# Token sums moved between the Fourier gatings, and low parts one to a block, in a two-layer mixer kernel

## The edit

The second and third token sums (five VectorE operations, the second now computed from the third) are made in the Fourier stage after the butterflies of group 2, their high parts by ScalarE within group 2, their low parts after the butterflies of group 3, and the first sum before the last gating; the fourth sum and the remaining low parts follow that gating. P6 waits for both low parts, P7 for none. In the last pair P5 comes ahead of P2. In the merge, the low parts of the next branch's input are made one to a block ahead of blocks 2 to 5 (before: four ahead of block 5), and in the last branch the low part of a merged channel ahead of each block from 2 on (before: four within block 7 and four behind it; now two behind it).

```diff
--- before.py
+++ after.py
@@ -87,7 +87,8 @@
         if p:
             order += [("P3", p - 1), ("P4", p - 1)]
         if p < PAIRS:
-            order += [(name, p) for name in ("P6", "P7", "P2", "P5")]
+            last = ("P5", "P2") if p + 1 == PAIRS else ("P2", "P5")
+            order += [(name, p) for name in ("P6", "P7") + last]
     return order
 
 
@@ -549,13 +550,12 @@
                     else:
                         pe.wait_ge(tile_free[0], uses_of[0])
                         pe.wait_ge(tile_free[1], uses_of[1])
-                        pe.wait_ge(t_lo, l * 4 + 1)
+                        pe.wait_ge(t_lo, l * 4 + 2)
                 if name == "P7":
                     if p:
                         pe.wait_ge(s_sum, sum_at(l, "C12", p - 1))
                     else:
                         pe.wait_ge(tile_free[2], uses_of[2])
-                        pe.wait_ge(t_lo, l * 4 + 2)
                 if name == "P2":
                     pe.wait_ge(s_snap, snap_at(l, "P1", p))
                 if name == "P5":
@@ -1389,6 +1389,10 @@
                                    .rearrange("p (a b) -> p a b", a=2), ACT.Copy).then_inc(c_ri_s, 1)
                 act.wait_ge(c_mm, g1 * 5 + 5)
                 act.activation(c_ri[:, CTX, :], ps[:, 7, 0:256], ACT.Copy).then_inc(c_ri_s, 1)
+                if g == 2:
+                    act.wait_ge(t_sum, l * 4 + 2)
+                    act.activation(t3_hi[:, :, :], t3_f[:, :, :], ACT.Copy).then_inc(t_hi, 1)
+                    act.activation(t2_hi[:, :, :], t2_f[:, :, :], ACT.Copy).then_inc(t_hi, 1)
                 if g >= 2:
                     act.wait_ge(c_done, g1 - 1)
 
@@ -1454,15 +1458,9 @@
                         if (i, t) == (0, 2):
                             act.wait_ge(cond_in, 16 * (l + 1))
                             act.activation(cond_s[:, :, :], cond_b[:, :, :], ACT.Sigmoid).then_inc(cond_sig, 1)
-                        if (i, t) == (1, 0):
-                            act.wait_ge(t_sum, l * 3 + 1)
-                            act.activation(t2_hi[:, :, :], t2_f[:, :, :], ACT.Copy).then_inc(t_hi, 1)
-                        if (i, t) == (1, 1):
-                            act.wait_ge(t_sum, l * 3 + 2)
-                            act.activation(t3_hi[:, :, :], t3_f[:, :, :], ACT.Copy).then_inc(t_hi, 1)
                     act.drain()
                     act.sem_inc(g_ready, 1)
-                act.wait_ge(t_sum, l * 3 + 3)
+                act.wait_ge(t_sum, l * 4 + 4)
                 act.activation(h_hi[:, 0:4, HALF:T], t1_f[:, :, :], ACT.Copy).then_inc(t_hi, 1)
                 for i in range(2):
                     store(i)
@@ -1972,42 +1970,55 @@
                 dve.wait_ge(c_zs_s, g1 + 1)
                 dve.tensor_tensor(c_u[g][:, :], c_u[g][:, :], z_sz[:, g % 2, :], ALU.mult).then_inc(c_done, 1)
 
-            def split_y(l, order):
-                for k in range(HEADS):
+            def split_y(l, order, ks=range(HEADS)):
+                for k in ks:
                     dve.wait_ge(y_hi_s, l * 12 + (4 * order + k + 1))
                     dve.tensor_tensor(y_los[order][:, k, :], c_u[k][:, :], y_his[order][:, k, :].bitcast(F32),
                                       ALU.subtract).then_inc(y_lo_s, 1)
 
-            def token_sums(l):
-
-                hi = lambda k, c: h_hi[:, k:k + 4, c:c + HALF].bitcast(F32)
-                lo = lambda k, c: h_lo[:, k:k + 4, c:c + HALF].bitcast(F32)
+            token_hi = lambda k, c: h_hi[:, k:k + 4, c:c + HALF].bitcast(F32)
+            token_lo = lambda k, c: h_lo[:, k:k + 4, c:c + HALF].bitcast(F32)
+
+            def third_and_second(l):
+
                 dve.wait_ge(y_out, 16 * (l * 8 + 8))
-                dve.wait_ge(c_fin, (l + 1) * HEADS * 3)
-                dve.tensor_tensor(part3[:, :, :], hi(0, HALF), hi(0, 0), ALU.subtract)
-                dve.tensor_tensor(t3_f[:, :, :], lo(0, HALF), lo(0, 0), ALU.subtract)
-                dve.drain()
-                dve.tensor_tensor(t1_f[:, :, :], part3[:, :, :], t3_f[:, :, :], ALU.add)
-                dve.drain()
-                dve.tensor_tensor(t2_f[:, :, :], hi(4, HALF), t1_f[:, :, :], ALU.subtract)
-                dve.drain()
-                dve.tensor_tensor(t2_f[:, :, :], t2_f[:, :, :], lo(4, HALF), ALU.add).then_inc(t_sum, 1)
-                dve.tensor_tensor(part3[:, :, :], hi(4, HALF), hi(0, HALF), ALU.subtract)
-                dve.tensor_tensor(t3_f[:, :, :], lo(4, HALF), lo(0, HALF), ALU.subtract)
+                dve.tensor_tensor(part3[:, :, :], token_hi(4, HALF), token_hi(0, HALF), ALU.subtract)
+                dve.tensor_tensor(t3_f[:, :, :], token_lo(4, HALF), token_lo(0, HALF), ALU.subtract)
                 dve.drain()
                 dve.tensor_tensor(t3_f[:, :, :], part3[:, :, :], t3_f[:, :, :], ALU.add).then_inc(t_sum, 1)
-                dve.tensor_tensor(t4_f[:, :, :], hi(4, 0), t2_f[:, :, :], ALU.subtract)
-                dve.drain()
-                dve.tensor_tensor(t4_f[:, :, :], t4_f[:, :, :], lo(4, 0), ALU.add).then_inc(t_sum, 1)
-                low = ((t2_lo, t2_f, t2_hi), (t3_lo, t3_f, t3_hi))
-                for i, (dst, whole, top) in enumerate(low):
+                dve.drain()
+                dve.tensor_tensor(t2_f[:, :, :], token_hi(0, 0), t3_f[:, :, :], ALU.add)
+                dve.drain()
+                dve.tensor_tensor(t2_f[:, :, :], t2_f[:, :, :], token_lo(0, 0), ALU.add).then_inc(t_sum, 1)
+
+            def third_and_second_low(l):
+
+                for i, (dst, whole, top) in enumerate(((t3_lo, t3_f, t3_hi), (t2_lo, t2_f, t2_hi))):
                     dve.wait_ge(t_hi, l * 4 + i + 1)
                     dve.tensor_tensor(dst[:, :, :], whole[:, :, :], top[:, :, :].bitcast(F32),
                                       ALU.subtract).then_inc(t_lo, 1)
-                dve.wait_ge(t_hi, l * 4 + 3)
-                dve.tensor_tensor(h_lo[:, 0:4, HALF:T], t1_f[:, :, :], hi(0, HALF), ALU.subtract).then_inc(t_lo, 1)
+
+            def first_sum(l):
+
+                dve.wait_ge(c_fin, (l + 1) * HEADS * 3)
+                dve.tensor_tensor(t1_f[:, :, :], token_hi(0, HALF), token_hi(0, 0), ALU.subtract)
+                dve.drain()
+                dve.tensor_tensor(t1_f[:, :, :], t1_f[:, :, :], token_lo(0, HALF), ALU.add)
+                dve.drain()
+                dve.tensor_tensor(t1_f[:, :, :], t1_f[:, :, :], token_lo(0, 0), ALU.subtract).then_inc(t_sum, 1)
+
+            def fourth_and_lows(l):
+
+                dve.drain()
+                dve.tensor_tensor(t4_f[:, :, :], token_hi(4, 0), t2_hi[:, :, :].bitcast(F32), ALU.subtract)
+                dve.drain()
+                dve.tensor_tensor(t4_f[:, :, :], t4_f[:, :, :], t2_lo[:, :, :].bitcast(F32), ALU.subtract)
+                dve.drain()
+                dve.tensor_tensor(t4_f[:, :, :], t4_f[:, :, :], token_lo(4, 0), ALU.add).then_inc(t_sum, 1)
                 dve.wait_ge(cond_sig, l + 1)
                 dve.tensor_tensor(cond_b[:, :, :], cond_b[:, :, :], cond_s[:, :, :], ALU.mult).then_inc(cond_silu, 1)
+                dve.wait_ge(t_hi, l * 4 + 3)
+                dve.tensor_tensor(h_lo[:, 0:4, HALF:T], t1_f[:, :, :], token_hi(0, HALF), ALU.subtract).then_inc(t_lo, 1)
                 dve.wait_ge(t_hi, l * 4 + 4)
                 dve.tensor_tensor(t4_lo[:, :, :], t4_f[:, :, :], t4_hi[:, :, :].bitcast(F32),
                                   ALU.subtract).then_inc(t_lo, 1)
@@ -2101,8 +2112,10 @@
                     for i in range(2):
                         dve.wait_ge(g_stored[i], pair_stored(l, PAIRS - 1 + i))
                 for j in range(KD):
-                    if j == 5 and order + 1 < len(BRANCHES):
-                        split_y(l, order + 1)
+                    if 2 <= j < 6 and order + 1 < len(BRANCHES):
+                        split_y(l, order + 1, (j - 2,))
+                    if order == len(BRANCHES) - 1 and j >= 2:
+                        merged_low(l, j - 2)
                     n = order * KD + j
                     dve.wait_ge(g_in[j], 16 * (l * len(BRANCHES) + order + 1))
                     for t in range(NT):
@@ -2111,10 +2124,6 @@
                         dst = m_p[:, t, :] if order else merged[:, j, cols_of(t)]
                         dve.tensor_tensor(dst, seen(l, name, t), g_ring[:, j, cols_of(t)],
                                           ALU.mult).then_inc(free(l, name, t), 1)
-                        if order == len(BRANCHES) - 1 and j == KD - 1:
-                            merged_low(l, t)
-                    if order == len(BRANCHES) - 1 and j == KD - 1:
-                        merged_low(l, 3)
                     dve.drain()
                     if order:
                         dve.tensor_tensor(merged[:, j, :], merged[:, j, :], m_p[:, :, :].rearrange("p a b -> p (a b)"),
@@ -2148,15 +2157,20 @@
                 for g in range(HEADS):
                     if g + 1 < HEADS:
                         butterflies(l, g + 1)
+                    if g == 1:
```

(10 more changed lines are left out.)

## The program it belongs to

```python
h = rms_norm(x, norm_g) * (1.0 + scale[:, None, :]) + shift[:, None, :]
qa, ffa, fba, ia, za, qb, kb, vb, zb, uc, zc, gts = jnp.split(h @ w_in, split_idx, axis=-1)
...                      # y_a: gated recurrence, y_b: differential attention
y_c = fourier_mix(uc) * jax.nn.silu(zc)
g = jax.nn.sigmoid(gts).reshape(B, T, N_BRANCH, D_MODEL)
merged = (g[:, :, 0] * (y_a @ w_br_a) + g[:, :, 1] * (y_b @ w_br_b)
          + g[:, :, 2] * (y_c @ w_br_c))
x_new = x + gate[:, None, :] * (merged @ w_out)
```

## The kernel as it stood

| what | value |
|---|---|
| median of 3 runs | 3079.29 us (3077.92 to 3079.4) |
| profiled execution: its time, its span | 3078.94 us, 3077.1 us |
| TensorE busy (matmul) | 2962.0 us, 96% of the span |
| VectorE busy | 1697.9 us, 55% |
| ScalarE busy | 1090.1 us, 35% |
| GpSimd busy | 946.9 us, 31% |
| mean granted clock | 0.989 of full speed |
| chain that ended last, by engine | TensorE 88%, VectorE 4%, GpSimd 3%, ScalarE 2% |

### One profiled run, no edit

One profiled execution on the slowest core, in us unless ns is written; L12 is line 12 of the kernel. 1 busy time (PEld: TensorE's weight loads), 2 busy tenths in 40 slices (PEclk: granted clock), 3 DMA queues, 4 the chain that ended last, 5 costly groups with the idle time before them and its releaser, 6 DMA issues.

```text
span 3077.1 us, 45563 instructions
## 1 busy us (share of the span) xinstructions
PE 2962.0 (96%) x18800; PEld 2869.9 (93%) x18800; DVE 1697.9 (55%) x2122; ACT 1090.1 (35%) x2000; POOL 946.9 (31%) x632
## 2 busy tenths in 40 slices
PE   7999999999999899999979999999999998999999
PEld 4999998999999899999979999999999998999999
DVE  5645765666541876446247555765665337443551
ACT  5334345656542211111043344466655422111010
POOL 1211111111111888534322111111111128664441
PEclk9999999999999999999999999999999999999999
DMA  5111111111111344544210111111110122334441
GB/s 219 33 34 40 39 43 55 36 40 44 38 42 36 130 164 172 191 172 152 88 45 28 32 39 46 58 47 37 34 44 31 56 80 94 120 136 181 153 146 73
DMA packets 73982, 249.75 MB, mean 81 GB/s; under 512 B 8880, under 2 KB 16176, under 8 KB 71984
## 3 DMA queue, kind: packets, MB, share of 16 engines
q1 hardware_dynamic: 41232, 142.50, 14.1%
q10 hardware_dynamic: 32544, 104.34, 9.4%
HBM read 184.41 MB, written 54.00 MB: 77 GB/s over the span
## 4 chain that ended last, share of the span: by engine, by line
PE 88%; DVE 4%; POOL 3%; ACT 2%; issue 1%; DMA 1%; DVEq 1%; ACTq 0%; SPq 0%; POOLq 0%
PE ps L499 49%; PE ps L577 15%; PE ps L750 4%; PE ps L653 4%; PE ps L726 2%; PE ps L727 2%; PE ps L737 2%; POOL w_lo L973 1%; PE ps L687 1%; POOL w_hi L971 1%; PE ps L790 1%; DVE h_hi L2096 1%; PE ps L792 1%; DVE b_kl L1880 1%; PE ps L710 1%
## 5 line engine op out<-in xcount | busy, mean ns | idle before, releaser
L499 PE MATMUL ps<-h_hi,w_hi 128*128 128x384 f32 x2592 | 885.6, 342 | 17.9 <-DVE h_lo L1698 13.9
L991 POOL CAST w_hi<-w_raw 128x1024 fp32r<-128x1024 f32 (+1 forms) x156 | 157.1, 1007 | 1953.6 <-PE ps L499 1923.3
L499 PE MATMUL ps<-h_hi,w_lo 128*128 128x384 f32 x2208 | 741.3, 336 | 0.0
L499 PE MATMUL ps<-h_lo,w_hi 128*128 128x384 f32 x2208 | 741.1, 336 | 0.0
L499 PEld LDWEIGHTS ps<-h_hi,w_hi 128*128 128x128 f32 x2592 | 489.0, 189 | 22.6 <-issue 22.1
L499 PEld LDWEIGHTS ps<-h_hi,w_lo 128*128 128x128 f32 x2208 | 417.0, 189 | 1.1 <-issue 0.6
L499 PEld LDWEIGHTS ps<-h_lo,w_hi 128*128 128x128 f32 x2208 | 416.2, 189 | 0.0
L993 POOL TENSOR_TENSOR w_lo<-w_raw,w_hi 128x1024 fp32r<-128x1024 f32 (+1 forms) x156 | 380.7, 2440 | 12.5
L1902 DVE TENSOR_REDUCE stat<-ps 128x1 f32<-128x1152 f32 (+1 forms) x144 | 178.1, 1237 | 189.0 <-PE ps L727 188.2
L577 PE MATMUL ps<-h_hi,w_hi 128*128 128x288 f32 x704 | 152.2, 298 | 7.8 <-ACT stage L1479 3.3
L750 PEld LDWEIGHTS ps<-b_wt,b_v 128*128 128x128 f32 x1168 | 135.8, 191 | 24.1 <-ACT b_wt L1327 24.1
(11 more groups left out here) (308 smaller groups left out, 5945.1 us busy)
## 6 DMA issues: line engine op xcount, KB each, us to landing
w_raw<-in_w_full SPq DMA_DIRECT2D x128, 512.0 KB, 3.7
g_keep<-stage ACTq DMA_DIRECT2D x48, 576.0 KB, 2.8
g_ring<-g_keep SPq DMA_DIRECT2D x48, 576.0 KB, 4.0
ada_late<-in_ada_late ACTq DMA_DIRECT2D x32, 512.0 KB, 3.7
c_u<-y_keep ACTq DMA_DIRECT2D x24, 576.0 KB, 7.7
pair_raw<-in_w_full SPq DMA_DIRECT2D x24, 512.0 KB, 4.6
w_raw<-in_w_half SPq DMA_DIRECT2D x48, 256.0 KB, 2.9
ada_group<-in_ada_first SPq DMA_DIRECT2D x8, 1024.0 KB, 16.4
```

Source lines behind the costliest of these rows:

```text
L499: mm = pe.matmul(ps[:, bank, 0:TILE], w[:, slot, k, :], r[:, k, cols_of(t)], start=(k == 0 and i == 0), stop=(k == kt - 1 and i == 2))
L991: pool.tensor_copy(w_hi[:, slot, 0:kt, :], raw).then_inc(w_hi_done, 1)
```

## Expected

The prediction took TensorE to set the end. It summed 20.7 + 15.7 + 2 - 7 = 31.4 us of gain, so 3079.3 - 31.4 = about 3048 us, range 3040 to 3060 us.

## Timing with the edit

New time over old: 0.987, so faster.

The changed kernel takes 3037.14 us, median of 4 runs (3035.62 to 3038.99), beside 3078.61 us before (4 runs, 3075.35 to 3079.4): 41.5 us less, a ratio of 0.987 with a 95% interval of 0.9856 to 0.9884.

The account below looks back on a forecast made before the run.

Parts of the forecast that it names:

- 20.7 us for one named wait: Head of the seven-product stage: P6's waits for VectorE's low part of the second token sum, one per layer, counted as gone.
- 7 us of new ones: Head of the seven-product stage: new TensorE waits, from P6's weight split and ScalarE's work, estimated at 3.5 us per layer.
- That the sums fit into the Fourier stage: Fourier stage: five sums at group 1, at most 4.75 us each, overrun VectorE's idle 13.22 us by a few microseconds at worst.
- The way to a slower kernel: Fourier-stage sums delay group 3's butterflies and slow GpSimd's splits: 10 us or more per layer back, near 3090 us; slower: 0.03.
- nearly all of 15.7 us of waits: Merge: TensorE waits of 10.4, 2.7 and 2.6 us, from low parts made four in a row, counted as nearly all gone.
- 2 us to this reordering: Last pair of the seven-product stage: P2 moved behind P5 saves about 2 us.
- 15.7 forecast: The prediction's size for the token sums, their new waits and the new order of P2 and P5 together: 15.7 us.

## Afterwards

### Why the forecast had the direction right and the size wrong

**What the change gained, outright.** The main cause is that VectorE's token sums no longer stand at the head of the seven-product stage, where they held up VectorE's own low parts, ScalarE's copy and GpSimd's weight splits. With this part of the change alone (and the new order of P2 and P5 in the last pair) the kernel took 3049.44 us beside 3078.53, 29.1 us less, of 41.5 us for the whole. The stage begins with P1, P6, P7, P2 and P5 of the first pair, then P1 of the second, then P3 and P4 of the first. Before, its first seven products took 40.23 us in the first layer where 22.4 us are full speed, afterwards 24.71 us. In both kernels the seventh (P3) started within 0.06 us of the end of GpSimd's split of its weights, 16.16 us sooner after the change.

**The step that failed: 20.7 us for one named wait, less 7 us of new ones.** The prediction took the 20.7 us that TensorE waits ahead of P6 as the whole price of the sums, and set 7 us of new waits against it, in part because GpSimd was slow beside VectorE (3.46 us for one low part of P6's weights). But GpSimd was slow beside those very sums: once they were gone, the same operation took 1.30 us. With the sums moved alone, TensorE waited 2.7 us for GpSimd's splits where it had waited 2.6: the 7 us were next to nothing. Two more gains stood at nothing in the sum: the 3.3 us ahead of P2, which needs ScalarE's copy of P1, made behind the high part of the fourth sum; and 5.1 us less of busy time for the same instructions, since TensorE ran at its lower clock around the waits (P6 took 5.33 us instead of 3.20). The named wait was not the limit either. GpSimd worked through its splits without a wait, from P6's to P3's in 32.11 us before and 21.07 us after, and P6's own split was done only 2.56 us before P6 started. By these rows the 20.7 us could go, as forecast, only with the faster GpSimd, on which the prediction did not count; to that extent the term came out by luck. That VectorE's sums were what slowed GpSimd is read from operations that run side by side, not tried alone.

**Was the low clock the missing term?** Not by itself. When the pause of the kernel before was filled with idle multiplies, the clock stayed at 1.00 through P6, which fell to 3.36 us, and the time did not move (ratio 1.0001, 0.9992 to 1.0011): P2 still started 24.38 us after P1, beside 24.30. The chain through VectorE and ScalarE fixed that moment, and GpSimd's splits fixed the start of P3, 0.05 us after the end of its split. But once these chains are out of the way a pause does cost more than its length: with P6 made to wait 8.18 us in the changed kernel the time grew by 18.3 us, of which the low clock accounts for 4.6. How the gain divides between waits and clock is therefore not a question with one answer; the moments at which P2 and P3 could start are.

**That the sums fit into the Fourier stage: right, with a slip.** Five sums at the 4.75 us each that the prediction allowed are 23.75 us, 10.5 us more than the 13.22 us of idle time, not a few. They took 2.56 us each there, VectorE still idled 3.96 us before the next butterflies, and TensorE was busy for all of 84 us in both kernels. The way to a slower kernel that the prediction named (butterflies too late, near 3090 us) did not come about.

**The merge: too much.** The prediction counted nearly all of 15.7 us of waits. Alone, this part brought 11.1 us (ratio 0.9971, 0.9961 to 0.9981). Spreading the low parts did fit into the blocks, but the first one was put ahead of the third block, before its input had been loaded: VectorE stood 5.62 us behind that load in the first layer, and TensorE waited 5.9 us in the two layers. With the low parts one block later the kernel took 3032.21 us, 4.9 us less, and the wait was gone. The prediction priced VectorE's operations and did not ask when their data would be there.

**P2 behind P5 in the last pair: about nothing.** The prediction gave 2 us to this reordering. The two waits of 0.9 us ahead of P3 that it was to remove are gone, but a stop of 0.85 us per layer ahead of the first branch product is new, so the 2 us counted for it should have been near none. This was read from the traces and not tried alone.

The two errors in size, 13.4 us too little for the sums with the new order of P2 and P5 (15.7 forecast, 29.1 measured alone) and 4.6 us too much for the merge (15.7 and 11.1), leave 8.8 of the 10.1 us by which the gain was forecast too small.

### What to carry to other kernels

A wait by name is the price of a late chain only if nothing behind it depends on the same chain: follow the late engine to the last consumer that it holds, look for an engine that works without a gap up to the next start (a wait is put down to the releaser that came last, and another may stand close behind it), and compare when that consumer could start with how long its work takes at full speed. Before moving work to an earlier place in the order of an in-order engine, ask of every operand when it arrives there, not only whether the engine has time.

### What the runs showed of the hardware that I had not expected

The granted clock fell not only around long pauses: in the kernel before it was 0.57 from 1052 to 1056 us, just after a wait of 1.92 us, and with the pause ahead of P6 filled with idle multiplies it was 0.50 over the 6 us after a wait of 3.22 us. Nor did equal waits have equal effects: after the wait of 2.07 us ahead of P3 it was 1.00 in the changed kernel and 0.64 (1049.3 to 1054 us) in the kernel with the sums moved alone. Keeping TensorE busy with idle multiplies held the clock at 1.00 there, but it moved the drop to the next stop.
